# Two of eight decode-state updates placed between convolution and scan, with outer products on GpSimd

## The diff under test

States 0 and 1 get buffers and semaphores of their own use and are loaded, updated and stored before the scan: state 0 on VectorE ahead of the linear recurrence, state 1 between the second and the third product `xw` of the prompt's chunk states. Their outer products are one GpSimd instruction each. B and C of the first four samples are loaded earlier. The late loop runs over states 2 to 7. The Exp of the decay moves into ScalarE's earlier Exp group, Silu of z stands right behind the last outer product, the sums of squares are two additions in place of a reduction, and TensorE takes the norm's sums after 5 tiles of w_proj_a and not after 7.

```diff
+        early_st = [... for v in (arena(5120, 2048), plain_t[:, (Z + 8) * NT:(Z + 8) * NT + 2048])]
 # GpSimd
             spread_m(0)
+            load_early(0)
+            pool.wait_ge(S["bc_stored"], 16)
+            load_bc(0)
+            pool.wait_ge(S["hist_stored"], 96)
+            load_early(1)
+            pool.wait_ge(S["smp_ready"], 1)
+            pool.wait_ge(bc_landed[0], 64)
+            outer_product(0)
+            store_early(0)
+            pool.wait_ge(S["y_step"], 1)
+            outer_product(1)
+            store_early(1)
             pool.wait_ge(filled, index["hl1"] + 1)
             pool.wait_ge(S["gated_ready"], 1)
-            load_state(0)
+            load_state(2)
...
-                if i == 2:
-                    pool.wait_ge(S["bc_stored"], 16)
-                    load_bc(0)
...
                 if i == 5:
-                    load_state(1)
+                    load_state(3)
...
-            load_state(2)
-            load_state(3)
-            for i in range(TS):
+            load_state(4)
+            load_state(5)
+            for i in range(2, TS):
...
 # ScalarE
             act.wait_ge(emptied["s"], nth["ig7"] + 1)
+            act.wait_ge(S["smp_ready"], 1)
+            nc.scalar.activation(da_s, da_s, ACT.Exp).then_inc(S["da_exp"], 1)
...
-            act.wait_ge(S["smp_ready"], 1)
-            nc.scalar.activation(da_s, da_s, ACT.Exp).then_inc(S["da_exp"], 1)
             take_tiles(42, 48)
...
+                if g == 0:
+                    act.wait_ge(early_stored[0], 16)
                 nc.scalar.copy(s0T[:, 512 * g:512 * g + 512], b[:, :]).then_inc(emptied["s"], 1)
...
             act.wait_ge(S["hl_stored"], 32)
+            act.wait_ge(early_stored[1], 16)
             decay_between(0)
...
+            outer_product(7)
+            take_tiles(first + 6, first + 8)
             act.wait_ge(S["acc_emptied"], 56)
             nc.scalar.activation(plain[:, Z:Z + 16, :], plain[:, Z:Z + 16, :], ACT.Silu).then_inc(S["z_silu"], 1)
...
 # TensorE
-            project(9, KT, lambda k: plain[:, GATE + k, :], 0, 0, 7)
+            project(9, KT, lambda k: plain[:, GATE + k, :], 0, 0, 5)
...
-            project(9, KT, lambda k: plain[:, GATE + k, :], 0, 7, 8)
+            project(9, KT, lambda k: plain[:, GATE + k, :], 0, 5, 8)
 # VectorE
             done("smp_ready", V.tensor_tensor(x_s, x_s, ...))
+            dve.wait_ge(S["da_exp"], 1)
+            step_state(0, early_st[0], early_loaded[0], 16)
             dve.wait_ge(S["u_ready"], 1)
             lx = conv[:, LX:LX + KT, :]
...
             for g in range(GROUPS):
                 if g > 1:
                     dve.wait_ge(filled, index[f"fs{g - 2}"] + 1)
+                if g == 2:
+                    step_state(1, early_st[1], early_loaded[1], 16)
                 for w, c in ((0, 0), (1, 0), (2, 1)):
                     ins = V.tensor_tensor(xw[g % 2][:, w], ...)
                 done("xw_ready", ins)
...
-            for i in range(TS):
+            for i in range(2, TS):
+                j = i - 2
+                step_state(i, st[j % 4], st_loaded[j % 4], 16 if j < 2 else 32)
             dve.wait_ge(S["z_silu"], 1)
...
             def sum_group(g):
+                t = Z + 4 * g
                 dve.wait_ge(S["ysq_ready"], g + 1)
-                done("ysum_ready", V.tensor_reduce(rstd[:, g, 0:TP], plain[:, Z + 4 * g:Z + 4 * g + 4, 0:TP].rearrange("p t n -> p n t"), AXX, ALU.add))
+                done("ypair_ready", V.tensor_tensor(plain[:, t:t + 2, 0:TP], plain[:, t:t + 2, 0:TP], plain[:, t + 2:t + 4, 0:TP], ALU.add))
+                dve.wait_ge(S["ypair_ready"], g + 1)
+                done("ysum_ready", V.tensor_tensor(rstd[:, g, 0:TP], plain[:, t, 0:TP], plain[:, t + 1, 0:TP], ALU.add))
```

More of the change, by code:

```diff
@@ L150, in build @@
               for v in (conv_t[:, LX * NT:LX * NT + 2048], arena(0, 2048), arena(2048, 2048), arena(T0 + 4224, 2048))]
+        early_st = [v.rearrange("p (l n) -> p l n", n=NS) for v in (arena(5120, 2048), plain_t[:, (Z + 8) * NT:(Z + 8) * NT + 2048])]
         outer = [v.rearrange("p (l n) -> p l n", n=NS) for v in (ex_t[:, :], arena(4096, 2048))]
@@ L256, in build @@
             pick_e_ready pick_ready rms_in rms_ready router_loaded sg_ready silu_done smp_ready sq_sum sqrt_done
-            sq0_ready ssq0_set st_done u_ready u_filled u_taken usq_ready part_ready urms_ready rstd_ready ug_ready vec_loaded vec_set w_used wdec_exp wdec_in wr_scaled logits_filled logits_ready rank0_filled rank0_taken rank12_filled total_filled
+            sq0_ready ssq0_set st_done u_ready u_filled u_taken usq_ready part_ready urms_ready rstd_ready ug_ready vec_loaded vec_set w_used wdec_exp wdec_in wr_scaled logits_filled rank0_filled rank0_taken rank12_filled total_filled
             pick0_ready nffx_loaded x_filled x_taken
             x_var x_diag xs_back xs_out xn_ready xt_filled xt_ready xw_ready y_copied y_final y_step y_stored ys_back ys_out
-            yrms_ready ysq_ready ysum_ready columns_set rows_set yr_ready yz_ready z_silu""".split()
+            ysq_ready ysum_ready ypair_ready columns_set rows_set yr_ready yz_ready z_silu""".split()
         S = {name: sem(name) for name in names}
         st_loaded, st_stored = [sem(f"st_loaded{i}") for i in range(4)], [sem(f"st_stored{i}") for i in range(4)]
+        early_loaded, early_stored = st_loaded[2:4], st_stored[2:4]
         m_spread, c_spread = [sem(f"m_spread{i}") for i in range(2)], [sem(f"c_spread{i}") for i in range(2)]
@@ L437, in load_state, with outer_product, load_early, store_early @@
             def load_state(i):
-                nc.gpsimd.dma_start(st[i % 4], states("state_ssd", i)).then_inc(st_loaded[i % 4], 16)
+                j = i - 2
+                nc.gpsimd.dma_start(st[j % 4], states("state_ssd", i)).then_inc(st_loaded[j % 4], 16)
+            def outer_product(i):
+                nc.gpsimd.tensor_tensor(outer[0], bc[0][:, i, 0].unsqueeze(1).to_broadcast([P, 16, NS]),
+                                        x_s[:, :, i].unsqueeze(2).to_broadcast([P, 16, NS]), ALU.mult).then_inc(S["outer_ready"], 1)
+            def load_early(i):
+                nc.gpsimd.dma_start(early_st[i], states("state_ssd", i)).then_inc(early_loaded[i], 16)
+            def store_early(i):
+                pool.wait_ge(S["st_done"], i + 1)
+                nc.gpsimd.dma_start(states("out_9", i), early_st[i]).then_inc(early_stored[i], 16)
             pool.wait_ge(S["diag_ready"], 1)
@@ L495, in _ @@
                     nc.gpsimd.dma_start(y_dram.rearrange("(r l) b -> r l b", r=P), y_s).then_inc(S["ys_out"], 16)
-                nc.gpsimd.dma_start(states("out_9", i), st[i % 4]).then_inc(st_stored[i % 4], 16)
-                if 1 <= i < TS - 3:
-                    pool.wait_ge(st_stored[(i - 1) % 4], 16 * ((i - 1) // 4) + 16)
+                nc.gpsimd.dma_start(states("out_9", i), st[j % 4]).then_inc(st_stored[j % 4], 16)
+                if j in (1, 2):
+                    pool.wait_ge(st_stored[j - 1], 16)
                     load_state(i + 3)
@@ L666, in _ @@
                     act.wait_ge(bc_landed[0], 64)
-                    outer_rows(0, 4 * i - 8, 4)
+                    act.wait_ge(S["y_step"], 2)
+                    outer_rows(2, 4 * i - 8, 4)
             act.wait_ge(filled, index["y13"] + 1)
-            outer_product(1)
+            outer_product(3)
             first = 48 + FILLED
-            take_tiles(first, first + 1)
-            take_tiles(first + 1, first + 2)
-            outer_product(2)
+            take_tiles(first, first + 2)
+            outer_product(4)
             take_tiles(first + 2, first + 3)
-            outer_product(3)
             act.wait_ge(bc_landed[1], 64)
[L677 to L681, removed]
+            outer_product(5)
+            take_tiles(first + 3, first + 5)
+            outer_product(6)
+            take_tiles(first + 5, first + 6)
+            outer_product(7)
+            take_tiles(first + 6, first + 8)
             act.wait_ge(S["acc_emptied"], 56)
             nc.scalar.activation(plain[:, Z:Z + 16, :], plain[:, Z:Z + 16, :], ACT.Silu).then_inc(S["z_silu"], 1)
-            take_tiles(73, 74)
+            take_tiles(first + 8, first + 9)
             def square_gated(tiles, cols, n):
@@ L692, in _ @@
                 if g % 2:
-                    take_tiles(74 + g // 2, 75 + g // 2)
+                    take_tiles(first + 9 + g // 2, first + 10 + g // 2)
+            take_tiles(first + 11, 73)
             square_gated((0, 16), slice(TP, NT), GROUPS + 1)
             nc.scalar.activation(rms0[:, 0:1], ones[:, 0:1], ACT.Sqrt)
-            take_tiles(76, 79)
+            take_tiles(73, 77)
             b = take_bank(act, "gn")
             nc.scalar.activation(y_rms, b[0:GROUPS, 0:NT], ACT.Sqrt, bias=eps_col[0:GROUPS, :], scale=4.0 / 2048).then_inc(emptied["s"], 1)
-            take_tiles(79, 80)
+            take_tiles(77, 80)
             act.wait_ge(S["acc_emptied"], 72)
```

(17 more changed lines are left out.)

## The program it belongs to

```python
# per decode sample b (sequence length 1), S is state_ssd[b]
S = S * exp(dt * A)[:, None, None] + (dt * x)[:, :, None] * B[:, None, :]   # outer product
y = (S * C[:, None, :]).sum(-1) + d_skip[:, None] * x
y = y * silu(z)                                       # gating; prompt tokens too
y = y * rsqrt(mean(y * y, group of 512) + EPS) * ssd_norm
branch_b = y @ w_proj_b
merged = sigmoid(g_a) * branch_a + sigmoid(g_b) * branch_b
```

## The kernel as it stood

| what | value |
|---|---|
| time, median of 3 runs | 1435.81 us (1431.34 to 1437.69) |
| profiled execution: its own time, its span | 1435.64 us, 1433.5 us |
| busy over the span: PE, DVE, ACT, POOL | 97%, 29%, 18%, 2% |
| PE busy in 164-200, 200-215, 215-226, 226-282 us | 32.16, 15.00, 11.00, 55.64 us |
| PE busy in 282-318, 318-337, 337-370, 370-427 us | 35.81, 13.92, 30.34, 57.00 us |
| granted TensorE clock in 318-337, 337-370 us; in the other six | 0.91, 0.95; 1.00 |
| data moved in 282-318, 318-337 us | 390, 385 GB/s |
| last w_in chunk in the chain of waits | 26.82 us from issue, from 296.63 us |
| PE waited for copies by ACT at 191.16 and 199.77 us | 2.12 and 1.25 us |
| table load of the decay's Exp on ACT | 1.28 us, from 197.85 us |
| Silu of z on ACT | 337.74 to 341.46 us |

### Profiler output for the unedited kernel

The page is one execution under the profiler, slowest core; times in us unless marked ns, Lnnn a source line. Parts: engine busy times, 40 slices in busy tenths (PEclk is TensorE's granted clock), DMA queues, the critical chain, the costliest instruction groups (busy, mean ns, idle before and its releaser), DMA issues.

```text
span 1433.5 us, 16482 instructions
## 1 busy us (share of the span) xinstructions
PE 1392.4 (97%) x6508; PEld 738.3 (52%) x6508; DVE 418.0 (29%) x1076; ACT 261.6 (18%) x582; POOL 34.5 (2%) x56
## 2 busy tenths in 40 slices
PE   9999999988999999999999999999999999999896
PEld 7888878877788543333333433333333333343232
DVE  3754355795311221121111211212112111121122
ACT  2113363584201310100101101001010010110003
POOL 1000002110000000000000000000000000000000
PEclk9999999999999999999999999999999999999998
DMA  9444429797676489999999999999999999999993
GB/s 241 146 146 124 144 88 261 249 393 259 225 223 277 151 344 394 425 428 427 427 428 427 429 425 429 427 427 428 427 428 427 427 428 427 427 429 427 427 429 135
DMA packets 103504, 488.62 MB, mean 341 GB/s; under 512 B 10019, under 2 KB 73723, under 8 KB 76503
## 3 DMA queue, kind: packets, MB, share of 16 engines
q1 hardware_dynamic: 94792, 460.47, 79.9%
q0 software_dynamic: 4608, 24.41, 4.9%
q10 hardware_dynamic: 4034, 2.72, 0.7%
HBM read 476.64 MB, written 11.19 MB: 340 GB/s over the span
## 4 chain that ended last, share of the span: by engine, by line
PE 84%; DMA 10%; ACT 3%; DVE 2%; issue 1%; ACTq 1%; SPq 0%; DVEq 0%
PE bank L291 82%; DMA ring<-in_w_down 5%; PE bank L850 2%; DMA plain_conv<-in_w_down 2%; DMA ring<-in_w_in 2%; DMA ring<-ac_dram 1%; DVE rstd L1531 1%; DMA plain_conv<-in_norm_mix 0%; ACT plain_conv L573 0%; DVE ring L1527 0%; ACT plain_conv L683 0%; ACT ring L602 0%; DVE plain_conv L1717 0%; ACT ring L597 0%; ACT ring L606 0%
## 5 line engine op out<-in xcount | busy, mean ns | idle before, releaser
L291 PE MATMUL bank<-ring,plain_conv 128*64 128x512 f32 x2304 | 522.0, 602 | 5.1 <-DMA ring<-in_w_down 4.4
L291 PEld LDWEIGHTS bank<-ring,plain_conv 128*64 128x64 f32 x2304 | 159.2, 138 | 326.9 <-issue 324.7
L291 PE MATMUL bank<-exn,ring 128*128 128x264 f32 (+1 forms) x1168 | 266.0, 389 | 8.8 <-DMA ring<-in_w_in 5.1
L291 PE MATMUL bank<-plain_conv 128*64 128x512 f32 (+5 forms) x1072 | 269.3, 528 | 4.9 <-issue 4.4
L291 PEld LDWEIGHTS bank<-exn,ring 128*128 128x128 f32 (+1 forms) x1168 | 220.2, 190 | 51.1 <-issue 6.5
L1661 DVE TENSOR_TENSOR xT<-xT,bank 128x264 f32<-128x264 f32 x128 | 54.9, 429 | 490.0 <-PE bank L291 489.0
L291 PEld LDWEIGHTS bank<-plain_conv 128*64 128x64 f32 (+3 forms) x1072 | 115.6, 160 | 100.6 <-issue 95.3
L291 PE MATMUL bank<-exn,plain_conv 128*64 128x512 f32 x384 | 114.7, 596 | 1.4 <-ACT plain_conv L798 0.9
L744 ACT ACTIVATE plain_conv<-plain_conv 128x512 f32<-128x512 f32 x32 | 20.1, 630 | 381.9 <-DVE plain_conv L1666 381.9
L1666 DVE TENSOR_SCALAR plain_conv<-bank 128x512 f32<-128x512 f32 x32 | 22.0, 688 | 209.7 <-PE bank L291 209.7
L291 PE MATMUL bank<-ring 128*128 128x264 f32 (+3 forms) x520 | 80.4, 336 | 0.4 <-DVE ring L1496 0.3
(11 more groups left out here) (271 smaller groups left out, 660.5 us busy)
## 6 DMA issues: line engine op xcount, KB each, us to landing
ring<-in_w_gate_up SPq DMA_DIRECT2D x96, 2048.0 KB, 22.8
ring<-in_w_down SPq DMA_DIRECT2D x48, 2048.0 KB, 25.0
ring<-in_w_in SPq DMA_DIRECT2D x36, 1024.0 KB, 5.4
exn<-in_w_gate_up SPq DMA_DIRECT2D x15, 2048.0 KB, 23.9
plain_conv<-in_w_gate_up SPq DMA_DIRECT2D x15, 2048.0 KB, 25.5
exn<-in_w_down SPq DMA_DIRECT2D x8, 2048.0 KB, 26.5
plain_conv<-in_w_down SPq DMA_DIRECT2D x8, 2048.0 KB, 26.8
ring<-in_w_proj_b SPq DMA_DIRECT2D x8, 1024.0 KB, 6.6
```

The source lines that it names most:

```text
L291: return nc.tensor.matmul(out, w, x, start=start, stop=stop)
```

## Forecast, written ahead of the run

The prediction took TensorE to set the end nearly everywhere. Its terms, -11.0 - 1.0 + 6.4 = -5.6 us, gave 1430 us, range 1423 to 1438.

## On the chip

About level: a run takes 0.2% less time than it did.

| | before | changed |
|---|---|---|
| time, median of 20 runs each | 1435.85 us (1431.34 to 1438.24) | 1433.07 us (1431.25 to 1434.41) |
| ratio of the runs | | 0.998, 95% interval 0.9973 to 0.9987 |
| profiled execution: its own time, its span | 1435.64 us, 1433.5 us | 1432.86 us, 1431.1 us |

The change makes the kernel faster by 2.8 us (1.9 to 3.9 by the interval). The forecast was 1430 us, 5.8 us faster. Some 0.4 us of the gain lies outside the profiled span: an execution takes 2.1 us longer than its span before, and 1.7 us longer with the change.

The account below looks back on a forecast made before the run.

Parts of the forecast that it names:

- the late gain: Around the late decode states: TensorE's waits for the last w_in chunk and for ScalarE both vanish, minus 11.0 us.
- the price ahead of the scan: State 1 delays the third product: TensorE stands still 5.1 us, plus some 1.3 us of lower clock, plus 6.4 us.
- The two late waits: TensorE's waits of 5.08 us for the last w_in chunk and 2.66 us for ScalarE, both expected to vanish.
- the other two losses: TensorE's late losses with slower matmuls behind: 6.6 us at the w_in chunk, 4.4 us at the wait for ScalarE.
- The slack in front: Before the prompt states: state 0 fills 17.16 us of VectorE's idle time; some 4 us of overrun is absorbed.
- The earlier Exp: Moving the exponential into the earlier Exp group drops a table load before a tile copy: minus 1.0 us.
- The experts: The expert stage moves along unchanged; no gain or loss of its own was given.
- The rival named in the prediction: GpSimd outer product takes about 10 us, w_in chunk stays late, half the late gain lost: near 1439 us; slower 0.14.

## Review

### Why the prediction was wrong by half: both sides were right in kind, and both sizes leaned the same way

The prediction had the kernel at 1430 us, 5.8 us faster; it takes 1433.07, 2.8 us faster than 1435.85 (ratio 0.998, 0.9973 to 0.9987). The step that failed is the size of the late gain, put at 11.0 us from one profile where four give 8.1 on average; the price ahead of the scan, put at 6.4 us, was too small as well. The main cause of the measured outcome is this: fewer late states free TensorE of two late waits, worth 4.7 to 10.6 us by four profiles of the kernel before, and the early updates, almost wholly that of state 1 between the second and third product ahead of the scan, take 7.4 us of it back in one profile and 9.0 in another. With state 1 back in the late loop, and the rest of the change kept, the kernel took 1427.7 us beside 1434.4 for the kernel before (ratio 0.9956, 0.9939 to 0.9974).

**The two late waits would vanish: right.** The wait for the last chunk of the input weights w_in (5.08 us before) and the one for ScalarE behind gating and sums (2.66 us) are gone; TensorE still waits 0.25 and 0.66 us there for tile copies. Gating starts at 327.0 us, right behind the last state, as forecast; before it started at 341.5 us. The forecast spoke of three waits around the change; its profile has a fourth, 2.12 us for a tile copy at 191.16 us, which stays (2.24 us).

**They would bring 11.0 us: this step failed by its size.** It took waits and low clock from one profiled execution. In three of four executions of the same kernel the wait for the last w_in chunk was 5.08, 2.81 and 5.61 us, and the matmuls behind it lost 1.6 to 2.6 us. In the fourth that chunk came in time; TensorE waited 2.24 us for the next one, the first of w_proj_a, and the matmuls behind lost nothing. The wait for ScalarE, always about 2.7 us, cost clock in one of four. The late stage, from the last 12 input tiles to the start of w_proj_b, takes 76.86 us in both profiles of the changed kernel, and 81.53 to 87.41 us before. So 11.0 us was near the upper end and the average of the four is 8.1; these four were also somewhat faster than the median (1433.9 us on average), so the typical value may lie above 8.1; it is not settled more closely. Over the whole stretch from the first transposes (some 163 us) to the start of w_proj_b the profiles average 204.5 us before and 203.6 after, 0.9 us apart where the medians say 2.8. Of the difference 0.4 us lies outside the profiled span; the other 1.5 us stays open, and single profiles of the kernel before lie between 200.4 and 207.3 us.

**A price of 6.4 us for state 1 ahead of the third product `xw` of the prompt's chunk states: right in kind, too small.** The product was forecast 5.1 us late, and TensorE waited 5.13 us in both profiles. The low clock behind it was put at 1.3 us "by the size of the other two losses", but these were 1.6 and 1.7 us, and the 36 matmuls behind the wait took 7.58 and 8.29 us where they need 5.45, which is 2.1 and 2.8 more. The stretch from the last input tile of that stage to the scan's first filler tiles grew by 7.4 and 9.0 us; 0.8 of the 9.0 belong to the first product, which came late in that profile. With matmuls on constants in the place of the wait the 36 took 5.45 us, so the low clock is the price of standing still there.

**The slack in front would absorb state 0: right for state 0, not for both outer products.** The outer product of state 0 on GpSimd took 3.64 us, not the estimated 5, but started only when B and C had landed, so the state began at 190.60 us and the recurrence at 196.39, 5.6 us later than before and not 4. With state 1 back in the late loop that was absorbed: TensorE did not wait for the first product. With both outer products early, the second held up one of VectorE's instructions in the recurrence by 3.3 us, and TensorE waited 0.5 to 1.1 us for the first product in three of four profiles. In the fourth the 96 matmuls ahead ran 1.7 us slower, which hid it.

**The earlier Exp would bring 1.0 us: right.** The stretch from the first transposes to the end of that stage's input tiles shrank by 1.2 to 1.3 us in five of six profiles with the move; in the sixth slower matmuls took it back.

**The experts would pass everything on: right.** From the start of w_proj_b to the end all eleven profiled executions, of seven kernels, take 1062.7 to 1064.0 us, though the weights stream at some 427 GB/s through most of it.

**What the prediction didn't see: in front of the scan the transfers of state 1 can cost too.** With states 0 and 1 loaded and stored but not computed, the kernel took 1431.8 us beside 1436.3 for the kernel before, a ratio of 0.9975 and nearly that of the change. The product was on time, but a store of the prompt's final states took 12 us among the state transfers, ScalarE waited 6.6 us for its buffer, and TensorE waited 5.2 us in the scan's first step. In the changed kernel itself that store landed within 5.6 us and nothing waited for it, so there the price is the update's. With state 1 behind the fourth product the kernel took 1429.0 us (ratio 0.9965), with 3.9 us of waits in the scan's first steps, behind state 1 and its store. The late reordering alone (Silu of z, the sums of squares and the norm's sums moved, all eight states late) brought nothing (1434.8 beside 1434.4 us): the wait for ScalarE was gone, and TensorE waited 5.59 us for the last w_in chunk in its profile. Whether the late chunk ate the gain in the other executions too is not shown.

The rival named in the prediction, a slow GpSimd outer product with a w_in chunk that stays late, did not come about.

### What to carry to other kernels

Work moved forward into an engine's idle time has to be checked against every engine that waits there, for its transfers as well as for its instructions: here one of two moved states earned its place and the other cost more than it gave. A sum of waits from a single profile is one execution's sum; where a wait hangs on a transfer or is followed by a low clock, take a second profile before pricing its removal. Where two waits stand in a row, removing the second alone need not show in the time: here it took away a wait of 2.7 us and gained nothing measurable.

### What the runs showed of the hardware

GpSimd and VectorE stopped each other. GpSimd's timeline in the changed kernel:

```profile
186.82 3.64 POOL L444 TENSOR_TENSOR exn<-plain_conv,small 128x2048 f32<-128x2048 f32 x1 [2.21 <-DMA plain_conv<-bc_dram]
...
196.56 5.68 POOL L444 TENSOR_TENSOR exn<-plain_conv,small 128x2048 f32<-128x2048 f32 x1 [2.71 <-DVE rstd L1484]
```

Alone the outer product takes 3.64 us. The second one starts 0.17 us into a VectorE instruction that ends at 198.74 us, and ends at 202.24, 3.5 us after that. VectorE's next instruction starts at 198.78 and takes 5.68 us instead of 2.36, ending 2.2 us after GpSimd. Each was held up until the other's instruction was done. By the Trainium skill, "SBUF — State Buffer", section "Who interferes with whom", a VectorE instruction with two inputs in SBUF and a GpSimd instruction that reads SBUF share a read interface, and whichever comes second is blocked until the first is done; the trace agrees, 3.3 us for VectorE and 2.0 us for GpSimd. It cost TensorE 0.5 to 1.1 us in three of four profiles with both outer products early, as most of it fell into the slack ahead of the products.

The granted clock fell after waits of 2.2 to 5.6 us in some executions and not in others. Behind the same wait of 2.64 to 2.68 us the same 16 matmuls took 5.49 us once and 3.80 us three times. Behind a wait of 2.24 us, 96 matmuls ahead of the scan took 23.29 us once and 21.60 us in five other profiles. After the waits of 5.08 to 5.61 us ahead of w_proj_b, six in all, the matmuls behind took 1.6 to 2.8 us longer each time.
